# Attention in 64-row tiles, with the output projection inside the loop

### Which function is being tuned?

```python
h = rmsnorm(x, norm_g)                       # x: 2048 x 1024 per core
p = h @ w_in                                 # a_val, a_glu, a_gate, q, k, v, b_gate
y_a = conformer_conv_branch(a_val, a_glu, ...) * silu(a_gate)         # 512 channels
# differential attention, 4 heads, two maps of head dim 64, value dim 128
w = softmax(q1 @ k1.T / 8) - lam * softmax(q2 @ k2.T / 8)
o = rmsnorm_per_head(w @ v, head_g) * (1 - lam_init)
y_b = o * silu(b_gate)                       # 512 channels
x = x + concatenate([y_a, y_b]) @ w_out      # 1024 x 1024
out = rmsnorm(x, fin_g)
```

### Which lines change?

The attention loop has position tiles outside and heads inside: 64 rounds of 128 queries and one head, four groups each, every group with four tiles of 128 keys. There are still 256 groups and the Exp keeps its size. The value matmuls are split into the two halves of 64 keys, which accumulate in two PSUM banks; VectorE adds the halves. Scores take two PSUM banks each, the values two, the output projection two. From round 8 on, each even round has one output accumulation of eight 128-row matmuls (half a tile, 28 of the 32) between two groups of scores. Residual, row sums and final norm of tiles 0 to 12 are done in the loop (the norm on GpSimd), and their stores too. `Eb` has five buffers instead of three. `x` for the residual has 11 buffers, and five tiles are loaded into buffers used before.

```diff
-        def pv(g):
+        def values(c):
...
+            if c % 4 == 0 and r > 0:
+                pe.wait_ge(s_dc, 2 * r)
+            pe.wait_ge(s_e, c + 1)
+            for i in range(4):
+                kt = 4 * (c % 4) + i
                 for j in range(2):
-                    for q2 in range(2):
-                        ins = pe.matmul(PB[:, 2 * st + q2, j * 256:j * 256 + 129],
-                                        lhsT=Eb[:, g % 3, j, kp * 256 + q2 * 128:kp * 256 + (q2 + 1) * 128],
-                                        rhs=Vg[:, kt, h, 0:129], start=(kt == 0 and j == 0), stop=(kt == NT - 1),
-                                        skip_group_check=True)
+                    for a in range(2):
+                        ins = pe.matmul(PS[:, 4 + a, j * 256:j * 256 + 129],
+                                        lhsT=Eb[64 * a:64 * a + 64, c % NE, j, i * 128:(i + 1) * 128],
+                                        rhs=Vg[64 * a:64 * a + 64, kt, h, 0:129], start=(kt == 0 and j == 0),
+                                        stop=(kt == NT - 1), skip_group_check=True)
             ins.then_inc(s_pv, 1)
+
+        def out_group(k):
+            t, hf = k // 2, k % 2
...
+            if hf == 0:
+                pe.wait_ge(d_yt[t % 2], 16 * (t // 2 + 1))
+            if 2 <= k < NK:
+                pe.wait_ge(s_res, k - 1)
+            for ft in range(8):
+                ins = pe.matmul(PS[:, out_bank(k), :], lhsT=yT[:, ft, t * 128:(t + 1) * 128],
+                                rhs=wout[:, ft, hf * 512:(hf + 1) * 512], start=(ft == 0), stop=(ft == 7))
+            ins.then_inc(s_po, 1)
...
-        for g in range(NG_ITERS):
-            if g + 2 < NG_ITERS:
-                scores(g + 2)
-            pv(g)
...
+        for r in range(NR):
+            scores(4 * r + 2)
+            if r >= LAG and r % 2 == 0:
+                out_group((r - LAG) // 2)
+            scores(4 * r + 3)
+            values(4 * r)
+            values(4 * r + 1)
+            if r + 1 < NR:
+                scores(4 * r + 4)
+            values(4 * r + 2)
+            if r + 1 < NR:
+                scores(4 * r + 5)
+            values(4 * r + 3)
+        pe.wait_ge(s_e, NGRP)
+        for k in range(NK, 2 * NT):
+            out_group(k)
...
+        def add_halves(r):
+            dve.wait_ge(s_pv, 4 * r + 4)
+            if r >= 2:
+                dve.wait_ge(s_dr, 5 * (r // 2))
+            low, high = [PS[:, 4 + a, :].rearrange("p (j c) -> p j c", j=2)[:, :, 0:129] for a in range(2)]
+            acc = ob[:, r % 2, :, 0:129]
+            dve.tensor_copy(out=acc, in_=low).then_inc(s_dc, 1)
+            dve.wait_ge(s_dc, 2 * r + 1)
+            dve.tensor_tensor(out=acc, in0=high, in1=acc, op=ALU.add).then_inc(s_dc, 1)
...
+        for b in range(1, NR + 1):
+            add_halves(b - 1)
+            if b % 4 == 1 and b > 4:
+                head_sum((b - 5) // 4)
+            if b % 4 == 2 and b > 4:
+                head_scale((b - 6) // 4)
+            if b % 2 == 1 and b > LAG:
+                residual((b - LAG - 1) // 2)
+            if b % 2 == 0:
+                combine(b // 2 - 1)
+            if b % 4 == 0 and b >= LAG + 4 and b < NR:
+                row_squares((b - LAG - 4) // 4)
...
+        for t in range(NT - 1):
+            square(t)
+            if t >= 2:
+                row_factor(t - 2)
+            head_factor(t)
+            gate(t)
+            if t >= 2:
+                final_norm(t - 2)
```

More of the change, by code:

```diff
@@ L27 @@
 VW = 130
-NP = NT // 2
-NG_ITERS = 32 * NP
+NR = 4 * NT
+NGRP = 4 * NR
+NE = 5
+NXR = 11
+LAG = 8
+NK = (NR - LAG) // 2
 def build():
@@ L107, in build @@
     wpw, _ = sb("wpw", [128, NGR, 512], BF16, at=W_at + 8192)
[L108 to L110 removed]
+    Eb, _ = sb("Eb", [128, NE, 2, 512], BF16, at=Z_at + 16384)
+    at_t, _ = sb("at_t", [128, 4, 128], F32, at=Z_at + 26624)
+    at_o, _ = sb("at_o", [128, 2, 4, 128], F32, at=Z_at + 28672)
+    ob, _ = sb("ob", [128, 2, 2, 130], F32, at=Z_at + 32768)
     yb, _ = sb("yb", [128, NT, 512], BF16, at=sga_at)
@@ L113, in build @@
     fgB, _ = sb("fgB", [128, D], F32, at=u2_at + 12288)
[L114 to L121, removed]
+    junk5, _ = sb("junk5", [128, D], BF16, at=Z_at + 34880)
+    xr_at = ([Z_at + 4096 * i for i in range(4)] + [Wc_at, Wc_at + 4096, W_at, W_at + 4096]
+             + [u2_at + 4096 * i for i in range(3)])
+    xr = [sb("xr%d" % t, [128, D], F32, at=xr_at[t % NXR])[0] for t in range(NT)]
+    PS = nc.alloc_psum_tensor("PS", [128, 8, 512], F32)
+    PA = PS[:, 0:4, :]
+    PB = PS[:, 4:8, :]
+    PBb = PS[:].bitcast(BF16)[:, 4:8, :]
     pe, act, dve, pool, sp = nc.tensor, nc.scalar, nc.vector, nc.gpsimd, nc.sync
@@ L131, in build @@
     d_xr, d_o = sem("d_xr"), sem("d_out")
-    d_xq = [sem("d_xq%d" % i) for i in range(3)]
+    d_xq = [sem("d_xq%d" % i) for i in range(NT - NXR)]
+    d_ot = [sem("d_ot%d" % i) for i in range(NT - NXR)]
     s_xtp, s_pj, s_cm, s_sm, s_pw, s_sc, s_pv, s_po = [
@@ L142, in build @@
     s_nrm = sem("dve_headnorm")
-    d_yq = [sem("d_yq%d" % i) for i in range(4)]
+    d_yt = [sem("d_yt%d" % i) for i in range(2)]
+    s_dc, s_ssq, s_l15, s_n15 = [
+        sem("dve_" + n) for n in ("halves", "rowsq", "lasthead", "lastgate")]
+    s_a15 = sem("act_lasthead")
+    s_hg, s_frs, s_fin, s_pout = [sem("pool_" + n) for n in ("hgain", "frs", "fin", "out")]
     s_mem, s_rs, s_add, s_cb, s_sq, s_hrs, s_tail = [
@@ L160, in build, with out_bank @@
     ov = out.rearrange("(b p j) d -> j b p d", j=NPH, p=128)
+    def out_bank(k):
+        return 6 + k % 2 if k < NK else k - NK
     SLAB_VALUE = [16, 16, 16, 32, 32, 32, 48]
@@ L287, in prog_pe, with scores @@
             ins.then_inc(s_pw, 1)
[L289 to L295, removed]
+        def scores(c):
+            r, h, t = c // 4, c // 4 % 4, c // 16
+            if c >= 2:
+                pe.wait_ge(s_e, c - 1)
+            for i in range(4):
+                kt = 4 * (c % 4) + i
                 for j in range(2):
-                    ins = pe.matmul(PA[:, 2 * (g % 2) + j, kp * 256:(kp + 1) * 256],
+                    ins = pe.matmul(PS[:, 2 * (c % 2) + j, i * 128:(i + 1) * 128],
@@ L298, in scores @@
                                     lhsT=KT[64 * j:64 * j + 64, h, kt * 128:(kt + 1) * 128],
-                                    rhs=QT[64 * j:64 * j + 64, h, q8 * 256:(q8 + 1) * 256], start=True, stop=True,
+                                    rhs=QT[64 * j:64 * j + 64, h, t * 128:(t + 1) * 128], start=True, stop=True,
                                     skip_group_check=True)
             ins.then_inc(s_sc, 1)
-        def pv(g):
[L304 to L312, removed]
-                for j in range(2):
-                    for q2 in range(2):
-                        ins = pe.matmul(PB[:, 2 * st + q2, j * 256:j * 256 + 129],
-                                        lhsT=Eb[:, g % 3, j, kp * 256 + q2 * 128:kp * 256 + (q2 + 1) * 128],
-                                        rhs=Vg[:, kt, h, 0:129], start=(kt == 0 and j == 0), stop=(kt == NT - 1),
-                                        skip_group_check=True)
-            ins.then_inc(s_pv, 1)
@@ new lines, in values @@
+        def values(c):
+            r, h = c // 4, c // 4 % 4
+            if c == 0:
+                pe.wait_ge(s_ya, 14)
+            if c % 4 == 0 and r > 0:
+                pe.wait_ge(s_dc, 2 * r)
+            pe.wait_ge(s_e, c + 1)
+            for i in range(4):
+                kt = 4 * (c % 4) + i
+                for j in range(2):
+                    for a in range(2):
[3 more added lines that the diff above has]
+                                        stop=(kt == NT - 1), skip_group_check=True)
+            ins.then_inc(s_pv, 1)
@@ new lines, in out_group @@
+        def out_group(k):
+            t, hf = k // 2, k % 2
+            if k == 0:
+                pe.wait_ge(d_wout, 16)
+                pe.wait_ge(s_ya, 16)
+            if hf == 0:
[6 more added lines that the diff above has]
+            ins.then_inc(s_po, 1)
@@ L405, in prog_act, with head_factor @@
         act.wait_ge(s_sil, NGR)
[L406 to L410, removed]
-                           scale=0.125).then_inc(s_e, 1)
+        for c in range(NGRP):
+            act.wait_ge(s_sc, c + 1)
+            if c >= NE:
+                act.wait_ge(s_pv, c - NE + 1)
+            act.activation(out=Eb[:, c % NE, :, :], in_=PS[:, 2 * (c % 2):2 * (c % 2) + 2, :], func=AF.Exp,
+                           scale=0.125).then_inc(s_e, 1)
+        def head_factor(p):
+            lo = 4 + 2 * p
+            act.wait_ge(s_l15, 2 * p + 2)
+            act.activation(out=small[:, LNA + lo:LNA + lo + 2], in_=small[:, SSA + lo:SSA + lo + 2], func=AF.Ln,
+                           scale=1.0 / 128, bias=EPS).then_inc(s_a15, 1)
+            act.wait_ge(s_a15, 2 * p + 1)
+            act.activation(out=small[:, RSA + lo:RSA + lo + 2], in_=small[:, LNA + lo:LNA + lo + 2], func=AF.Exp,
+                           scale=-0.5).then_inc(s_a15, 1)
```

(179 more changed lines are left out.)

48 lines of the change are left out of this document (7 added, 41 removed).

### What did one profiled run look like?

How to read it: one execution, slowest core, us unless ns; L and a number is a source line. 1 busy time by engine, 2 the same in 40 slices (tenths; PEclk the granted TensorE clock), 3 DMA queues, 4 the chain that set the end, 5 groups by cost and what they waited for, 6 DMA issues and landing times.

```text
span 579.7 us, 12937 instructions; the slowest of 8 cores (574.6 to 579.7 us)
## 1 busy us (share of the span) xinstructions
PE 547.9 (95%) x4754; PEld 297.9 (51%) x4784; DVE 260.3 (45%) x475; ACT 346.6 (60%) x461; POOL 152.2 (26%) x164
## 2 busy tenths in 40 slices
PE   0799999999999999999989999999999999999995
PEld 0355444444444444444556666666666666664442
DVE  1477121353357896595323332222233333337766
ACT  2464211221100022692879999999999999964444
POOL 2232000046667876000012222222222222221000
PEclk9999999999999999999989999999999999999998
DMA  8976946150307358005891000000000001144334
GB/s 162 283 246 103 213 107 110 36 92 1 74 0 158 85 89 107 0 1 167 181 231 80 3 1 2 2 3 3 1 2 3 1 3 38 38 139 154 146 145 181
DMA packets 25052, 49.15 MB, mean 85 GB/s; under 512 B 11936, under 2 KB 16160, under 8 KB 23712
## 3 DMA queue, kind: packets, MB, share of 16 engines
q1 hardware_dynamic: 21440, 36.73, 21.0%
q0 software_dynamic: 3264, 11.54, 12.9%
q10 hardware_dynamic: 288, 0.07, 0.1%
HBM read 43.07 MB, written 8.39 MB: 89 GB/s over the span
## 4 chain that ended last, share of the span: by engine, by line
PE 55%; ACT 34%; issue 6%; DMA 3%; DVE 1%; ACTq 1%; POOL 0%; DVEq 0%; POOLq 0%
ACT Eb L410 33%; PE PA L196 24%; PE PA L203 10%; PE PA L343 5%; PE PB L241 5%; PE PB L343 4%; DMA wsl<-w_in 3%; PE PB L315 2%; PE PA L284 1%; PE PB L284 1%; PE PA L297 1%; PE PB L173 1%; ACTq L409 1%; PE PB L247 1%; PE PB L249 0%
## 5 line engine op out<-in xcount | busy, mean ns | idle before, releaser
L410 ACT ACTIVATE Eb<-PA 128x1024 bf16<-128x1024 f32 x256 | 235.6, 1119 | 15.3 <-PE PA L297 15.1
L315 PE MATMUL PB<-Vg,Eb 128*128 128x129 bf16 x2048 | 161.6, 222 | 2.2 <-issue 1.9
L315 PEld LDWEIGHTS PB<-Vg,Eb 128*128 128x128 bf16 x2048 | 117.0, 98 | 56.5 <-issue 56.4
L196 PE MATMUL PA<-hT,wsl 128*128 128x512 bf16 x628 | 137.7, 379 | 0.6
L297 PE MATMUL PA<-QT,KT 64*128 64x256 bf16 x1024 | 101.3, 272 | 1.5 <-ACT Eb L410 1.1
L196 PEld LDWEIGHTS PA<-hT,wsl 128*128 128x128 bf16 x640 | 62.6, 98 | 75.7 <-issue 0.4
L203 PE MATMUL PA<-wsl,hT 128*128 128x512 bf16 x241 | 57.3, 387 | 5.3 <-DMA wsl<-w_in 3.6
L562 DVE RECIPROCAL small<-PB 128x4 f32<-128x4 f32 x32 | 5.8, 183 | 117.6 <-PE PB L315 117.6
L697 POOL TENSOR_TENSOR at_t<-at_o 128x512 f32<-128x512 f32 x16 | 16.6, 1039 | 152.3 <-DVE at_o L570 152.3
L297 PEld LDWEIGHTS PA<-QT,KT 64*128 64x128 bf16 x1024 | 36.4, 93 | 30.3 <-issue 3.4
L387 ACT ACTIVATE csq<-cT 128x512 bf16<-128x512 f32 x16 | 10.1, 630 | 58.8 <-DVE cT L529 57.0
(11 more groups left out here) (90 smaller groups left out, 487.4 us busy)
## 6 DMA issues: line engine op xcount, KB each, us to landing
xf<-x SPq DMA_DIRECT2D x16, 512.0 KB, 20.5
xr<-x SPq DMA_DIRECT2D x16, 512.0 KB, 9.6
out<-xr SPq DMA_DIRECT2D x15, 512.0 KB, 2.6
wsl<-w_in POOLq DMA_DIRECT2D x7, 1024.0 KB, 11.7
u<-uT SPq DMA_DIRECT2D x32, 64.0 KB, 4.0
QT<-yt SPq DMA_DIRECT2D x16, 128.0 KB, 5.9
KT<-yt SPq DMA_DIRECT2D x16, 128.0 KB, 2.3
wpw<-w_pw POOLq DMA_DIRECT2D x4, 512.0 KB, 7.0
```

Source lines behind the costliest of these rows:

```text
L196: ins = pe.matmul(PA[:, g % 4, :], lhsT=wsl[:, slot, dt, col * 128:(col + 1) * 128], rhs=hT[:, dt, tc * 512:(tc + 1) * 512], start=(dt == ...
L315: ins = pe.matmul(PB[:, 2 * st + q2, j * 256:j * 256 + 129], lhsT=Eb[:, g % 3, j, kp * 256 + q2 * 128:kp * 256 + (q2 + 1) * 128], rhs=Vg[: ...
L410: act.activation(out=Eb[:, g % 3, :, :], in_=PA[:, 2 * (g % 2):2 * (g % 2) + 2, :], func=AF.Exp, scale=0.125).then_inc(s_e, 1)
```

### What were the times without the change?

| what | us |
|---|---|
| time, median of 3 runs (lowest to highest) | 580.49 (580.47 to 582.14) |
| span of the profiled execution, slowest core | 579.7 |
| spans of the 8 cores | 574.6 to 579.7 |
| TensorE matmul busy | 547.9 (95%) |
| ScalarE busy | 346.6 (60%) |
| VectorE busy | 260.3 (45%) |
| GpSimd busy | 152.2 (26%) |

### What happened to the run time?

The edit cost 4.2% of the run time.

The kernel became slower: 602.2 to 610.5 us against 580.5 to 583.4 us before; the ratio is 1.042, 95% interval 1.035 to 1.048. (A run of 639 us, in which the cores of one die had a lower clock, is left out of these numbers.) The profiled execution has a span of 602.0 us (579.7 before).

The account below looks back on a forecast made before the run. ScalarE's 256 Exps were taken as the floor, 235 us: loop 281 + 235 + 24 = 540 us, then 9, 3.5 and 10.4 us behind it, together 563, near 562 us by the timed runs' clock; range 546 to 577.

Parts of the forecast that it names:

- some 40 us gained behind it: Behind the loop: of 62 us, mostly output projection, 28 of 32 half-tile accumulations move into the loop; 9, 3.5 and 10.4 us remain.
- Loop start near 281 us, and 23 us behind the last Exp: Attention loop's ends: 256 Exps take 235 us, the last ending at 516.8, so start near 281; 9, 3.5 and 10.4 us follow.
- the wait for the norm, gate and transpose: Behind the loop: the last tile's norm, gate and transpose remain, estimated at 9 us.
- the output matmuls: Behind the loop: about two output accumulations remain, 3.5 us.
- the end chain: End of the kernel: the chain from 569.3 us to the end of the span stays, 10.4 us.
- Value matmuls in 64-row halves overlap, 0.64 us a group: TensorE in the loop: values as overlapping 64-row pairs make a group 0.21 + 0.43 = 0.64 us instead of about 0.85.
- The way to slower that was feared: TensorE in the loop: value halves do not overlap, 0.21 + 0.86 us a group, loop ends near 632 us; slower overall 0.08.
- The milder case: TensorE in the loop: doubled instructions hold a group near 0.77 us, about 573 us in all; no chance of its own given.
- 28 accumulations cost 0.85 us each, 24 us together: Attention loop: with only two score buffers as cushion, each output accumulation loses some 0.85 us, 28 times, 24 us.
- TensorE's surplus in an even round: Round with an output accumulation: 4 x 0.64 + 1.74 + 0.2 = 4.5 us on TensorE against 3.67 us for four Exps.
- VectorE and GpSimd keep a quarter free: Attention loop: VectorE and GpSimd get more work, but each is estimated to keep about a quarter free.

### Why was the prediction wrong?

The prediction forecast 562 us, since 24 us lost in the loop would stand against some 40 us gained behind it; it came to 602 us in the profiled execution. Step by step:

- **Loop start near 281 us, and 23 us behind the last Exp.** Nearly right: 279.0 and 22.3 us. The start was counted back from the last Exp at the steady pace; the kernel before started at 278.0 us and lost 3.3 us in its first rounds. That the 23 us came out is luck in part: the wait for the norm, gate and transpose took 9.8 us (9 forecast), the output matmuls 6.5 us (3.5 forecast), at a granted clock of 0.77 from 580 us on, and the end chain 6.0 us (10.4 forecast).
- **Value matmuls in 64-row halves overlap, 0.64 us a group.** Nearly right: a score group starts at 446.42 us, the values behind it at 446.64 and the next scores at 447.10, 0.68 us in all. The way to slower that was feared, halves one after the other (1.07 us a group), did not happen. The Trainium skill, in "TensorE: Matmul & The Clock Gate", Part 3 on packing small matmuls, says that small matmuls placed in different tiles of the array run at the same time. The trace agrees: 16 value matmuls on 64 rows took 0.46 us to the next scores (446.64 to 447.10), where eight on 128 rows took 0.59 us before (401.40 to 401.99). (The milder case, 0.77 us a group, was put at about 573 us; by the same sum it gives 577.)
- **28 accumulations cost 0.85 us each, 24 us together.** This term of the loop's loss was too small: it measured 1.14 us, 28 times, 32 us. It took TensorE's surplus in an even round (4.5 against 3.67 us) as the whole loss. What counts is the order on TensorE. From the end of the Exp that frees a score buffer (442.98 us) it takes 0.14 us to the scores, 0.40 us of scores, 1.83 us of output matmuls, 0.35 us of scores and 0.13 us to the Exp that reads them (445.83): 2.85 us. The two score buffers filled by then last 1.72 us from there. With one output matmul of eight the loss at this place was zero.
- **VectorE and GpSimd keep a quarter free.** As an average right (VectorE was busy 65% of the time between 350 and 500 us, GpSimd 62%), and the step that failed most: on its strength the wait for VectorE was put at nothing. The value banks have no second set, so TensorE waits until VectorE has added the halves, and VectorE first finishes the combine of the two rounds before. In every second combine GpSimd's new work runs beside it: an instruction on two elements a row then took 1.24 us instead of 0.23, the two last ones 2.19 us together instead of 0.62. Ahead of the first Exp of even rounds 16.5 us were lost. With GpSimd's passes cut to 32 elements it was 6.1 us, so some 10 us are VectorE's lateness, and the rest is the 0.2 us that every odd round lost as well.
- **Not in the prediction:** the first eight rounds, before any output work, lost 11.8 us (3.3 us before), and the odd rounds 5.7 us, 0.2 us each; I put the latter down to the two value groups in a row (1.1 us) ahead of a score group, which was not tried by itself. Together with the two waits that makes 65.8 us lost, against 24 us forecast.

So of the 39 us between the forecast span of 563 us and the measured 602 us, 8 us are the accumulations, 16.5 us the loss ahead of the first Exp of even rounds, 11.8 us the first eight rounds and 5.7 us the odd ones; an earlier start and a shorter end took some 3 us off.

The main cause of the slowdown is thus the fixed order of TensorE's queue, which holds back ScalarE's next scores at two places: in each even round behind a whole output accumulation (32.0 us of the 62 us by which the loop grew), and in every second even round behind values that wait for VectorE (some 10 us). The two are not independent. Cutting the accumulation in two and spreading the halves over all rounds left the time at 602.3 us: 23 us less ahead of the fourth Exp of even rounds stood against 11.4 us more ahead of the first, and 8.5 us more in the odd rounds. Taking out seven of eight output matmuls gave 594.3 us, cutting GpSimd's four passes to 32 elements a row 594.8 us, and both of these 577.9 us. With the accumulation cut in two and GpSimd's passes short, and every output matmul in the loop, a round took 4.15 us where undisturbed, and the kernel 1.011 times the time of the one before instead of 1.042. That TensorE simply has too much work does not fit: all of its work is in that last run, and 43 us of it less bought 8 us, though at a lower granted clock (0.90 in one stretch of 50 us). Yet it has little to spare: two rounds are 8 x 0.68 + 1.9 = 7.3 us of its queue against 8 x 0.917 = 7.3 us of ScalarE's, so a wait is not made up for later. Why the first eight rounds lost 8.5 us more than before stays open.

### What carries over to other kernels?

When work is moved into a loop that another engine paces, compare the longest stretch of it between two inputs of the pacing engine with what the buffers in between last (here 2.85 us against 1.72 us); free time on average does not show this. Where an in-order queue has two waits, taking away one can bring out the other, as the cut accumulation did here (602.3 us), so a test that changes nothing clears neither: take both away together before a theory is dropped. And look at what a freed bank or buffer waits for on the other engine, with that engine's instruction times as they are beside its neighbour's new work.

### What did the runs show of the hardware?

Two of VectorE's instructions were stretched where they began behind one of GpSimd's. In the change the two-element instruction (L600) ran from 444.85 to 446.09 us and ended with GpSimd's multiply (L773, 444.80 to 446.07 us); in the next combine, at 453.98 us with no GpSimd instruction beside it, it took 0.23 us, and with GpSimd's passes cut to 32 elements 0.23 us on average. The last step of the combine (L607), 1.07 and 1.20 us beside GpSimd's gate and norm and 0.62 us for two without, took 347 ns before the change, when one of its inputs was read from PSUM instead of the SBUF buffer `ob`, and GpSimd had less to do. The instructions that read PSUM kept their 427 ns in both. The Trainium skill, in "SBUF — State Buffer", section "Who interferes with whom", calls the SBUF port pair shared by VectorE and GpSimd an exclusive lock; the two ends at 446.07 and 446.09 us agree with it. It went the other way too: GpSimd's square of 128x512 (L759) took 1.89 us where VectorE's row sum (L637) had begun 0.23 us ahead of it (455.17 and 455.40 us), against 1.04 us before, and the row sum kept its 1.22 us. In these rows the one that began first kept its time, and the other was late.

TensorE stood still now and then with no releaser in the profile, and its granted clock was lower behind it. The kernel with the accumulation cut in two and GpSimd's passes cut to 32 elements, by stretches (us, busy us of each engine with instructions, granted clock, share of the DMA engines, GB/s):

```profile
365.00:370.00 5.00, 4.80 (x137) 3.89 (x130) 1.52 (x4) 4.68 (x5) 0.25 (x1) 1.00 0.82 147
370.00:375.00 5.00, 0.57 (x15) 0.25 (x8) 3.35 (x9) 2.06 (x3) 1.88 (x1) 1.00 0.47 93
375.00:380.00 5.00, 4.96 (x90) 4.11 (x92) 0.00 (x0) 1.89 (x2) 0.77 (x3) 0.66 0.01 3
```

TensorE does next to nothing from 370 to 375 us, behind a stretch with the DMA engines 82% busy, and then has a granted clock of 0.66, part of the time 1.2 instead of 2.4 GHz. In the change three such gaps, of 3.4, 1.6 and 2.0 us, lie in the first 27 us of the loop, where the DMA engines are 92% busy; the kernel before has one, of 1.9 us at 290.96 us. The program has half again as many instructions (19,570 against 12,937), and the queue that brings instructions moved 1.05 MB against 0.66 MB. Whether TensorE waited for its instructions behind other transfers was not tried; it stays open, and with it the 8.5 us that the first eight rounds lost more than before.
